# Expert input weights loaded in two halves, gate and up, on a ring of three slots

## What was changed

The input weights of expert e (from the fourth on) are loaded by two transfers of 2 MB, first the gate columns, then the up columns, each with rows of 2 KB. The gate half waits only until the units of expert e - 3 are past their gate products, which TensorE signals with the first up product; the up half waits as the whole load did. Each half has its own semaphores for landing and its own "ready" count. TensorE and the engines that copy wait for the gate half ahead of q = 0 and for the up half ahead of q = 4. The first three experts are still loaded whole.

```diff
--- before.py
+++ after.py
@@ -1912,6 +1912,13 @@
         dims = "abc"[:len(shape)]
         return a.rearrange(f"p ({' '.join(dims)}) -> p {' '.join(dims)}", **dict(zip(dims, shape)))
 
+    def load_half(self, eng, half, e, sem, expert):
+
+        cols = slice(half * DE, (half + 1) * DE)
+        out = self.ring["w_in"][:, e % RING].rearrange("p (k n) -> p k n", k=KC)[:, :, cols]
+        src = self.weights["w_in"][ds(expert, 1)].rearrange("o (k p) n -> p (o k) n", p=P)[:, :, cols]
+        eng.dma_start(out, src).then_inc(sem, 16)
+
     def load(self, eng, name, e, sems=None, expert=None):
 
         out = self.ring[name][:, e % RING]
@@ -1945,11 +1952,14 @@
         s_nil = A.sem("waits_apart")
         s_k = A.sem("constants_loaded")
         A.sems += E.loaded["w_in"] + E.loaded["w_out"]
-        s_wi = [A.sem(f"w_in_loaded{j}") for j in range(RING)]
+        s_wg = [A.sem(f"w_gate_loaded{j}") for j in range(RING)]
+        s_wu = [A.sem(f"w_up_loaded{j}") for j in range(RING)]
         s_wo = [A.sem(f"w_out_loaded{j}") for j in range(RING)]
-        s_in = A.sem("experts_w_in_ready")
+        s_gate = A.sem("experts_w_gate_ready")
+        s_up = A.sem("experts_w_up_ready")
         s_out = A.sem("experts_w_out_ready")
-        s_ind = A.sem("units_past_w_in")
+        s_gated = A.sem("units_past_w_gate")
+        s_ind = A.sem("units_past_w_up")
         s_outd = A.sem("units_past_w_out")
         s_x = [A.sem(f"rows_loaded{j}") for j in range(2)]
         s_y = [A.sem(f"y_stored{j}") for j in range(2)]
@@ -2012,11 +2022,17 @@
                         sp.wait_ge(s_k, 32)
                     if e >= RING:
                         units_past, expert = past(sp, e - RING), at_position(sp, e)
-                        sp.wait_ge(s_ind, units_past)
-                        E.load(sp, "w_in", e, s_wi, expert)
+                        sp.wait_ge(s_gated, units_past)
+                        E.load_half(sp, 0, e, s_wg[e % RING], expert)
                     if e:
-                        announce(sp, "w_in", s_wi, e - 1, s_in)
-                announce(sp, "w_in", s_wi, NE - 1, s_in)
+                        announce(sp, "w_in", s_wg, e - 1, s_gate)
+                    if e >= RING:
+                        wait_at(sp, s_ind, units_past, s_nil)
+                        E.load_half(sp, 1, e, s_wu[e % RING], expert)
+                    if e:
+                        announce(sp, "w_in", s_wu, e - 1, s_up)
+                announce(sp, "w_in", s_wg, NE - 1, s_gate)
+                announce(sp, "w_in", s_wu, NE - 1, s_up)
 
             @block.gpsimd
             def _(pool):
@@ -2044,14 +2060,16 @@
                             ins.then_inc(past_w_in, 2)
                     return ins
 
-                def pair(out, lhsT, q, slot, start, stop):
+                def pair(out, lhsT, q, slot, start, stop, past_gate=None):
 
                     src, m = (wi, q) if q < 8 else (wo, q - 8)
                     half, k0 = (m // 4, 2 * (m % 4)) if q < 8 else (m // 2, 2 * (m % 2))
                     for i in range(2):
                         k = k0 + i
                         rhs = src[:, ds(slot, 1), k, half * 512:(half + 1) * 512].rearrange("p o n -> p (o n)")
-                        pe.matmul(out[column(0), half], lhsT[:, k, column(0)], rhs, start=start and i == 0, stop=stop and i == 1)
+                        ins = pe.matmul(out[column(0), half], lhsT[:, k, column(0)], rhs, start=start and i == 0, stop=stop and i == 1)
+                        if past_gate is not None and i == 0:
+                            ins.then_inc(past_gate, 2)
                         ins = pe.matmul(out[column(1), half], lhsT[:, k, column(1)], lane[:, q % LANE, i],
                                         start=start and i == 0, stop=stop and i == 1)
                     return ins
@@ -2077,14 +2095,15 @@
                         if j == 0:
                             pe.wait_ge(s_x0, 2)
                             pe.wait_ge(s_c0, LANE)
-                        pe.wait_ge(s_in, now_ready)
+                        pe.wait_ge(s_gate, now_ready)
                         for q in range(8):
                             if q == 0:
                                 ac_was("silu")
                             if q == 4:
                                 dv_was("h")
+                                pe.wait_ge(s_up, now_ready)
                             copied(q)
-                            pe_.step(f"{used[q]}_{j}", pair(ps_h, xT[:, j], q, now, q % 4 == 0, q % 4 == 3))
+                            pe_.step(f"{used[q]}_{j}", pair(ps_h, xT[:, j], q, now, q % 4 == 0, q % 4 == 3, s_gated if q == 4 else None))
 
                         pe.wait_ge(s_x[1 - j], i * 16 + 16 + 16 * j)
                         pe_.step(f"xT_{j}", transposes(1 - j, s_ind))
@@ -2130,7 +2149,9 @@
                 act.wait_ge(s_x0, 1)
                 act.dma_start(X[:, 0], T["xs_d"][2 * P:3 * P, :]).then_inc(s_x[0], 16)
                 first = slot_of(act, 3)
-                act.wait_ge(s_in, ready_of(act, 3))
+                first_ready = ready_of(act, 3)
+                act.wait_ge(s_gate, first_ready)
+                act.wait_ge(s_up, first_ready)
                 for q in range(1, LANE, 2):
                     copy(q, first).then_inc(s_c0, 1)
                 with act.Fori(0, n) as i:
@@ -2153,12 +2174,13 @@
                         copied("c11", 11, old, "u5")
                         pe_.wait(act, f"xT_{j}", i, apart=s_nil)
                         act.dma_start(X[:, 1 - j], T["xs_d"][ds(i * (2 * P) + (3 + j) * P, P), :]).then_inc(s_x[1 - j], 16)
-                        act.wait_ge(s_in, after_ready)
+                        act.wait_ge(s_gate, after_ready)
                         copied("n1", 1, after, "up")
                         pe_.wait(act, f"y0_{j}", i, apart=s_nil)
                         act.wait_ge(s_y[j], i * 16 + 16)
                         ac_.step(f"y0_{j}", act.activation(y[:, j, 0:512], ps_y[:, 0], ACT.Copy))
                         copied("n3", 3, after, "y0")
+                        act.wait_ge(s_up, after_ready)
                         copied("n5", 5, after, "y1")
                         ac_.wait(act, f"y0_{j}", i, apart=s_nil)
                         dv_.wait(act, f"y1_{j}", i, apart=s_nil)
@@ -2191,7 +2213,9 @@
                 dve.tensor_copy(xTv(0), ps_x[:]).then_inc(s_x0, 1)
                 copy = lambda q, slot: dve.tensor_copy(lane[:, q % LANE], part(q, slot))
                 first = slot_of(dve, 3)
-                dve.wait_ge(s_in, ready_of(dve, 3))
+                first_ready = ready_of(dve, 3)
+                dve.wait_ge(s_gate, first_ready)
+                dve.wait_ge(s_up, first_ready)
                 for q in range(0, LANE, 2):
                     copy(q, first).then_inc(s_c0, 1)
                 with dve.Fori(0, n) as i:
@@ -2215,9 +2239,10 @@
                         dv_.step(f"h_{j}", dve.tensor_tensor(h[:], sg[:], ps_h[:, 1], ALU.mult))
                         pe_.wait(dve, f"xT_{j}", i, apart=s_nil)
                         dv_.step(f"xT_{j}", dve.tensor_copy(xTv(1 - j), ps_x[:]))
-                        dve.wait_ge(s_in, after_ready)
+                        dve.wait_ge(s_gate, after_ready)
                         copied("n0", 0, after, "u6")
                         copied("n2", 2, after, "u8")
+                        dve.wait_ge(s_up, after_ready)
                         copied("n4", 4, after, "u10")
                         pe_.wait(dve, f"y1_{j}", i, apart=s_nil)
                         dve.wait_ge(s_y[j], i * 16 + 16)
```

## The computation

```python
def expert_block(args):
    tok, e = args
    gt, up = jnp.split(x_pad[tok] @ w_in[e], 2, axis=-1)   # w_in[e]: 1024 x (512 gate + 512 up)
    return (jax.nn.silu(gt) * up) @ w_out[e]               # w_out[e]: 512 x 1024

y_slots = lax.map(expert_block, (slot_tok.reshape(n_blocks, blk), blk_exp))
```

## Baseline

| | |
|---|---|
| time, median of 3 runs | 4229.91 us (4222.72 to 4234.25) |
| the profiled execution, its own time | 4226.03 us |
| its span in the profile | 4224.3 us |
| mean granted TensorE clock | 0.888 |
| busy: PE, DVE, ACT, POOL | 81%, 38%, 24%, 14% |
| expert stages in the span, from and to (us) | about 1630 to 2240 and 3530 to 4130 |
| input weights loaded inside these stages | 58 loads of 4096 KB, median 25.0 us from issue to landing |
| output weights loaded inside these stages | 58 loads of 2048 KB, 16.4 us |

### Profiler output for the unedited kernel

The page is one execution under the profiler, slowest core; times in us unless marked ns, Lnnn a source line. Parts: engine busy times, 40 slices in busy tenths (PEclk is TensorE's granted clock), DMA queues, the critical chain, the costliest instruction groups (busy, mean ns, idle before and its releaser), DMA issues. The chain is left out here.

```text
span 4224.3 us, 71040 instructions
## 1 busy us (share of the span) xinstructions
PE 3410.6 (81%) x27000; PEld 1926.4 (46%) x27001; DVE 1597.0 (38%) x3182; ACT 1005.2 (24%) x1566; POOL 599.1 (14%) x423
## 2 busy tenths in 40 slices
PE   5499986899985874999985889994896875999864
PEld 1166643888874441333331444543785441333221
DVE  0300011767675863322225410002655763222225
ACT  0000012222221212433332000112553212433222
POOL 0000001423241121000001000000550321000001
PEclk9699997999996887999997899996988987999987
DMA  9962222121213636999986221218544546999985
GB/s 398 381 242 70 76 108 90 39 74 39 70 40 101 200 132 251 376 370 396 382 343 252 69 66 55 70 50 165 140 100 135 166 159 234 375 400 375 375 318 211
DMA packets 335518, 833.73 MB, mean 197 GB/s; under 512 B 68894, under 2 KB 153648, under 8 KB 329545
## 3 DMA queue, kind: packets, MB, share of 16 engines
q1 hardware_dynamic: 249212, 499.11, 34.4%
q0 software_dynamic: 58656, 230.51, 13.7%
q10 hardware_dynamic: 27408, 100.66, 6.1%
HBM read 667.93 MB, written 166.51 MB: 198 GB/s over the span
## 5 line engine op out<-in xcount | busy, mean ns | idle before, releaser
L2054 PE MATMUL moe_ps_h<-experts_w_in,moe_xT 128*64 x1472 | 670.5, 615 | 102.9 <-DVE moe_lane L2192 61.3
L2055 PE MATMUL moe_ps_h<-moe_lane,moe_xT 128*64 128x512 f32 x1472 | 670.5, 615 | 0.0
L2054 PEld LDWEIGHTS moe_ps_h<-experts_w_in,moe_xT 128*64 128x64 f32 x1472 | 204.9, 142 | 526.7 <-issue 526.7
L2626 PE MATMUL qkv_ps<-qkv_hh,projections_wr 128*128 128x512 f32 (+1 forms) x1152 | 385.2, 491 | 22.1 <-DVE qkv_qsT L2577 19.6
L2054 PE MATMUL moe_ps_y<-experts_w_out,moe_hT 128*64 x768 | 343.6, 601 | 17.4 <-ACT moe_lane L2129 17.4
L438 PE MATMUL mix_ps<-first_mix,first_wr 128*128 128x344 f32 x1152 | 334.9, 454 | 22.0 <-issue 22.0
L2055 PE MATMUL moe_ps_y<-moe_lane,moe_hT 128*64 128x512 f32 x768 | 343.6, 601 | 0.0
L2129 ACT ACTIVATE moe_lane<-experts_w_in 128x1024 f32 x190 | 198.3, 1054 | 598.3 <-SPq L1975 264.2
L2626 PEld LDWEIGHTS qkv_ps<-qkv_hh,projections_wr 128*128 128x128 f32 x1152 | 194.2, 195 | 213.3 <-issue 190.4
L438 PEld LDWEIGHTS mix_ps<-first_mix,first_wr 128*128 128x128 f32 x1152 | 219.7, 191 | 136.8 <-issue 23.2
L2192 DVE COPY moe_lane<-experts_w_in 128x1024 f32 x190 | 129.6, 699 | 395.2 <-SPq L1975 170.2
(11 more groups left out here) (409 smaller groups left out, 5437.4 us busy)
## 6 DMA issues: line engine op xcount, KB each, us to landing
experts_w_in<-in_moe_w_in_dram SPq DMA_DIRECT2D x58, 4096.0 KB, 25.0
experts_w_out<-in_moe_w_out_dram POOLq DMA_DIRECT2D x58, 2048.0 KB, 16.4
ada_w<-in_ada_w_dram SPq DMA_DIRECT2D x32, 1536.0 KB, 21.5
moe_X<-t_xs_d ACTq DMA_DIRECT2D x52, 512.0 KB, 7.4
t_proj_d<-mix_ev POOLq DMA_DIRECT2D x48, 516.0 KB
experts_w_in<-in_moe_w_in_dram ACTq DMA_DIRECT2D x6, 4096.0 KB, 13.8
t_ysl_d<-moe_y ACTq DMA_DIRECT2D x48, 512.0 KB
wkv_raw<-t_proj_d SPq DMA_DIRECT2D x40, 516.0 KB
```

Of the source, the lines that this page charges most:

```text
L2054: pe.matmul(out[column(0), half], lhsT[:, k, column(0)], rhs, start=start and i == 0, stop=stop and i == 1)
L2055: ins = pe.matmul(out[column(1), half], lhsT[:, k, column(1)], lane[:, q % LANE, i], start=start and i == 0, stop=stop and i == 1)
L2626: ins = pe.matmul(ps[n % 2][:, s, 0:w], wr[:, n % 4, k, :], hh[:, 0, k, s * 512:s * 512 + w], start=(k == 0), stop=(k == KC - 1))
```

## On the chip

Run time went down by 1.1%.

The changed kernel takes 4182.65 us (median of 4, 4178.5 to 4190.16); the kernel before, over the same runs, 4232.08 us (4222.72 to 4240.14). The ratio is 0.9887, 95% interval 0.9865 to 0.9909: 49 us faster by the medians.

What follows compares the result with a forecast made beforehand. It took the two expert stages as close to two limits, TensorE and transfers. Of at most 49 us it counted half, 10 us tail and 7 us each bulk, 24 in all, less 2 for packets: about 4208 us, range 4180 to 4240.

Steps and rivals of the forecast that it cites:

- the early release of the gate half: Expert stages: gate slot free after the gate products, roughly 7 us earlier, its load filling time with nothing to fetch.
- the gate products start on 2 MB in place of 4 MB: Expert stages: gate products start when 2 MB have landed, instead of copies waiting for the whole 4 MB.
- the price: Cost of twice the packets from cutting the load in halves: 2 us taken off the 24 us gain.
- two bulk stretches: Bulk of both expert stages: could give back idle TensorE time, 15.5 and 14.7 us; 7 us counted in each.
- the tail: Last 160 us of the second expert stage: 58.2 MB at 412 GB/s takes 141 us, at most 19 us gained; 10 counted.
- Halving: Both expert stages: of the 49 us bound, half was counted, 24 us in all.
- strongest counter-case: Input weight loads: 2 KB rows at 21.5 bytes per ns make the time about 4248 us; slower had chance 0.16.

## Afterwards

### Why the prediction was right, and where its sum was not

**What happened.** The kernel became 49 us faster (ratio 0.9887, interval 0.9865 to 0.9909) because the gate half of a slot is released and reloaded earlier, and because the gate products start when 2 MB have landed, not 4 MB. With both put back and only the cut of the load left, the kernel took 4254.1 us and the gain was gone; the kernel before took 4233.3 us in the same runs. What changed in the traces is the supply of weights. In 300 us of the second expert stage, 6 of 40 slices of 7.5 us had moved less than 350 GB/s; after the change none moves less than 378 (in 400 us of the first stage, 7 of 40 slices of 10 us became 3). TensorE, which waits for these weights, lost 25.5 us of idle time over both stages and 14.7 us of busy time for the same products, the latter with a higher granted clock (0.96 to 0.97 and 0.92 to 0.95).

**The direction and its reason held.** The prediction said that the early release of the gate half fills time in which the queue had nothing to fetch, and that the gate products start on 2 MB in place of 4 MB. It put the release roughly 7 us earlier; in the traces the first gate half of a stage is issued 6.3 us ahead of its up half, which waits as the whole load did. Both effects were shown apart. With the release put back to late, the kernel took 4208.7 us; with both halves waited for together, 4200.9 us; with both put back, 4254.1 us. So by the ratios the early start alone is worth 41 us, the early release alone 48 us, and both 66 us. They overlap, by 23 us with an uncertainty of some 16, because either alone fills most of the same holes: in the first stage 7 of 40 slices lie below 350 GB/s with neither of them, 3 with the early start alone, 3 with the early release alone and 3 with both. Why the early start fills them, with the rule of release untouched, is argued only: TensorE then also reaches the release sooner.

**The gain was mis-sized: 24 us forecast, 66 us measured before the price.** The prediction bounded it by TensorE's idle time in two bulk stretches, 410 us of the first expert stage and 300 of the second (15.5 and 14.7 us), and by the bytes of the tail, the last 160 us of the second stage, at the best rate seen (19 us): 49 us at most. It took half: 7, 7 and 10 us. The 66 us are counted from the kernel with only the cut, which has more stalls to give back than the kernel before, so the two are not quite the same term; net of the price, 22 us were forecast and 49 measured. Between the same blocks of the two profiled executions the bulk of the first stage became 14.8 us shorter, that of the second 7.6, the tail 14.8, and all the rest of both stages 3. So what was taken too small lies inside these stretches. In the first bulk, for the same 1862 products, TensorE's idle time fell by 9.2 us (15.5 to 6.3), where half of it had been counted, and its busy time by 5.8 us (394.5 to 388.7), which had been counted as fixed. Over both stages busy time gave back 14.7 us: it holds the slow products behind each stall. Halving was a guess. The stall that the prediction read as its example, 10.35 us in the 21st block of the second stage, is 16.63 us after the change, with the transfers at 388 GB/s; the tail gained in the blocks around it.

**The price was mis-sized too, 2 us forecast, about 18 us measured.** With the cut alone, none of its benefits, the kernel has a ratio of 1.0043 (1.0024 to 1.0061), and the same cut with rows kept at 4 KB has 0.9985 (0.9964 to 1.0006). The number of transfers cost nothing that could be measured; a row of 2 KB is carried at 23.1 bytes per ns and one of 4 KB at 24.3. The prediction had this as its strongest counter-case, at 21.5 bytes per ns and a cost of 40 us, taken from a mean over packets of all sizes; the true rate is between. What the short rows cost once both helpers act was not measured. The two errors partly cancelled, and that is luck: the range was 4180 to 4240 us, with 4208 us as its likeliest time, and the 4183 us measured lie 3 us inside its lower edge.

The Trainium skill, "Perfetto Trace Analysis", section "DMA Optimizations", says that DMAs under 2 KB carry a significant overhead per transfer, and that splitting may let some start sooner and the whole finish sooner, if the DMA engines are generally idle. Here twice the number of transfers of 2 MB cost nothing, and their rows of 2 KB did. Splitting helped although the engines had a busy share of 0.97 and 0.98 in the bulk of the two stages: the mean hid slices down to 203 GB/s there, and with them filled TensorE waited less.

**How much hangs on the bytes.** With half of the input bytes left out, the first expert stage took 578.3 us with halves and 582.3 us with whole loads; with all bytes 601.4 and 614.7 us. So most of the 13.3 us that the change gives in this stage, 9.3 by these single executions, are there only when bytes are scarce. What remains is small and not settled: 4.0 us in this stage, 7.4 us in the second, and 5.9 us between the medians of the whole kernels, whose intervals overlap. After the change, leaving out half of the input bytes still took 23 us off the first stage. In the second stage such a comparison does not hold, since leaving bytes out changes how many products are made. What an early release with rows of 4 KB would give was not tried.

### What to carry to other kernels

A ring of few large slots can leave holes in transfers whose mean busy share is 0.97: look at the rate in slices, not at its mean, and release and reload a slot in the pieces in which it is read. Releasing early and starting early both help (48 and 41 us alone) but are not additive (66 us together), since each alone fills most of the same holes. Cut so that the rows in memory stay long if you can: here the cut through the rows cost 0.4% and the cut between them nothing.

### What the runs showed of the hardware

Rows of 2 KB in place of 4 KB lower the rate of a packet from 24.3 to 23.1 bytes per ns, and the rate of all queues together, in the stretch 1700 to 1750, from 412 to 401 GB/s. That a row as long as 2 KB still costs 5% was more than I expected. Twice the number of transfers, at 4 KB rows, showed no cost at a resolution of 0.2% of the whole time.
